# Splitting the 8192-byte rows of a weight stream into descriptors of 4096 bytes

## The chip, the cores and the metric

The kernel runs on all 8 cores of one Trainium2 chip in a single launch. The cores don't talk to each other: each of four groups of 64 positions belongs to two cores, and each of the two computes one half of the output columns. The metric is the device time of the slowest core, in microseconds (us), as the median over several runs.

## What is computed

One layer of a decoder trunk over 256 positions of width 1024, all in 32-bit floats. A conditioning vector makes six shift, scale and gate vectors (a product with a 1024x6144 matrix). The layer is a normalized and modulated attention with three branches (compressed, selected and windowed keys; with 256 positions the last two see every causal block), then a SwiGLU of hidden width 2816. Cut to its frame:

```python
c_act = jax.nn.silu(c)
mod = c_act @ ada_w[i] + ada_b[i]
sh_m, sc_m, g_m, sh_f, sc_f, g_f = jnp.split(mod, N_MOD, axis=-1)
h = modulate(rms_norm(x, norm_mix_w[i]), sh_m, sc_m)
y = nsa_mixer(h, ...)                      # projections 1024 x 2608, attention, output 1024 x 1024
x = x + (g_m[:, None, :] * y).astype(x.dtype)
h = modulate(rms_norm(x, norm_ffn_w[i]), sh_f, sc_f)
x = x + (g_f[:, None, :] * swiglu(h, w_gate, w_up, w_down)).astype(x.dtype)
```

What matters for this change is only how much weight data this takes and how it comes in: each core reads some 70 MB of weights and uses every byte once.

## The kernel before, in words

**One stream.** The host lays out every weight that a core needs in one tensor in device memory, `stream`, of 128 rows (one for each SBUF partition) and some 134,500 columns of 4 bytes. `stream_plan` (the list `PLAN`) cuts it along the columns into 74 tiles in the order of their use: 63 wide tiles of 2048 columns (8192 bytes in each partition, 1 MiB in all), one of 384 columns (`gates`), and at the very end ten narrow ones of 512 columns (`down_end`, 2048 bytes in each partition, 256 KiB in all). The order is: the first modulation (`mix`) between the key and value projections (`ck`, `v`), then `ffn_mod`, `q`, `cw1`, `gates`, `gm`, `w_out`, then three rounds of `gate` and `up` for the SwiGLU with `gf` behind the first, and the `down` tiles.

**One ring.** The tiles go into a ring of 14 slots (`ring`, 8192 bytes in each partition and slot). SyncE (SP) does nothing but issue them in order, at line 301. From the 15th tile on it waits before each issue until the tile 14 places earlier has been used: the semaphores `used` and `v_used` are raised by TensorE (PE) at the last matmul that reads a tile, `mod_used` by VectorE (DVE) at the modulation (line 532). Each slot has a semaphore of its own, `slot_in`, that each of the 16 DMA engines raises by one when its share of a tile has landed; PE (`arrived`) and DVE (`modulate`) wait for all 16.

**Other transfers.** Half of `x` (4096 bytes in each partition) goes out on SP ahead of the stream (line 289); the other half and a small table (968 bytes in each partition) are issued by ScalarE (ACT) on a queue of its own. The result, 1024 bytes in each partition, is the last issue of SP (line 303), behind the last two instructions of DVE (lines 721 and 722).

**Consumers.** The matmuls of lines 737 (64-position operands: `q`, `w_out`, the SwiGLU) and 761 (the key and value projections of all positions) and the custom multiply-and-sum of line 532 (the modulations) read the ring. The attention proper, between `cw1` and `w_out`, reads nothing of it but its DVE modulations (`ffn_mod`, `gm`). The last stretch of the kernel is the ten narrow tiles, the matmuls on them and the residual.

The whole of the code that the change touches is this loop:

```python
for n, (name, j, width) in enumerate(PLAN):
    if n >= NSLOT:
        ...
    at = STREAM_AT[n]
    sp.dma_start(ring[:, n % NSLOT, 0:width], dram["stream"][:, at:at + width]).then_inc(slot_in[n % NSLOT], 16)
```

Of the kernel before, what the change touches and what calls it, by code (L numbers as in the profile page):

```python
# [49 lines left out]
NFB = FT // P  # L50
SLOT = 2048
NSLOT = 14
NDOWN = 3
NDOWN_END = 2 * NFB - 4 * NDOWN

# [15 lines left out]
def stream_plan():  # L71
# [15 lines left out]
    for r, n in enumerate(ROUNDS):  # L87
# [3 lines left out]
        plan += [("gf", j, 2048) for j in range(2)] if r == 0 else []  # L91
    plan += [("down", n, 2048) for n in range(1, NDOWN)] + [("down_end", n, 512) for n in range(NDOWN_END)]
    return plan
# [21 lines left out]
def trunk_kernel(nc, dram):  # L115
    with ExitStack() as ctx:
        def sem(name):
            return ctx.enter_context(nc.semaphore(name))
# [17 lines left out]
        def sb(name, shape):  # L136
            return at(name, shape, region(sized(shape)))

        ring = sb("ring", [P, NSLOT, SLOT])
        small = sb("small", [P, NSMALL])  # L140
# [85 lines left out]
        small_in, x_in = sem("small_in"), [sem("x_in0"), sem("x_in1")]  # L226
        slot_in = [sem(f"slot_in{i}") for i in range(NSLOT)]
        used, v_used, mod_used, out_ready, out_done = (sem(n) for n in ("used", "v_used", "mod_used", "out_ready", "out_done"))
# [32 lines left out]
        def weights_of(name, n):  # L261

            return ring[:, TILE_AT[name, n] % NSLOT, 0:PLAN[TILE_AT[name, n]][2]]

        def done(name):

            return max(at_n for (n, _), at_n in USED_AT.items() if n == name) + 1
# [19 lines left out]
        @block.sync  # L287
        def _(sp):
            sp.dma_start(x_nat[:, 0, :], dram["x_nat"][0:P, :]).then_inc(x_in[0], 16)
            for n, (name, j, width) in enumerate(PLAN):  # L290
                if n >= NSLOT:

                    before = PLAN[n - NSLOT][0:2]
                    if before[0] == "v":
                        sp.wait_ge(v_used, before[1] + 1)
                    elif before[0] in MODS:
                        sp.wait_ge(mod_used, MOD_AT[before] + 1)
                    else:
                        sp.wait_ge(used, USED_AT[before] + 1)
                at = STREAM_AT[n]  # L300
                sp.dma_start(ring[:, n % NSLOT, 0:width], dram["stream"][:, at:at + width]).then_inc(slot_in[n % NSLOT], 16)  # L301
            sp.wait_ge(out_ready, 1)
            sp.dma_start(dram["result"], out_sb[:]).then_inc(out_done, 16)
            sp.wait_ge(out_done, 16)
# [420 lines left out]
        def _(pe):  # L725
# [261 lines left out]
            def down(name, tile, c):  # L987

                w = arrived(name, tile)
                for kk in range(w.shape[1] // 512):  # L990
                    pe.wait_ge(actT_ready, sum(c // 2 >= sum(ROUNDS[:r + 1]) // P for r in range(len(ROUNDS))) + 1)
                    last = col_tiles(bank[7], actT[:, c // 2, (c % 2) * TQ:(c % 2 + 1) * TQ], w[:, kk * 512:(kk + 1) * 512],
                                     c == 0, c == 2 * NFB - 1)
                    c += 1
                last.then_inc(used, 1)
                return c
# [26 lines left out]

            for name, n in [("down", n) for n in range(1, NDOWN)] + [("down_end", n) for n in range(NDOWN_END)]:
                chunk = down(name, n, chunk)
# [3 lines left out]
def lay_out(inputs):  # L1029
# [4 lines left out]
    def tiles(w, per):  # L1034

        k = w.shape[0] // P
        return np.ascontiguousarray(w.reshape(k // per, per, P, -1).transpose(0, 2, 1, 3).reshape(k // per, P, -1))
# [21 lines left out]
    for half in range(HALVES):  # L1059
# [22 lines left out]
        down = a["ffn_w_down"][0][f_rows][:, own]  # L1082
        m["down"], m["down_end"] = tiles(down[0:4 * NDOWN * P], 4), tiles(down[4 * NDOWN * P:], 1)
        m["x_nat"] = np.ascontiguousarray(a["x"][0][:, order])
# [36 lines left out]
```

## Time and profile before

| | |
|---|---|
| median of 2 runs | 223.85 us (223.35 to 224.35) |
| the profiled execution | 222.61 us |
| its span, first to last instruction, slowest core | 220.9 us |
| spans of the eight cores | 219.1 to 220.9 us |
| moved by DMA on the slowest core | 70.33 MB, 11,243 packets, 318 GB/s over the span |
| queue of SP (q1) | 69.54 MB, 94.4% of the time of 16 DMA engines |
| TensorE busy | 164.6 us, 75% |

The page of a profile tells of one core, the slowest. Busy times are per engine; the DMA share is the mean over the core's 16 DMA engines. A packet is what one descriptor moves in one go: the 63 wide tiles make 63 x 128 = 8064 packets of 8192 bytes, the narrow ones 1280 of 2048 bytes, and each transfer adds 16 tiny ones that raise its semaphore. The execution took 222.61 us, 1.7 us more than its span, and 1.2 us less than the median of the runs.

### The profile page before, as it was taken

To read this page: it belongs to the slowest core of one execution; us is meant where nothing else is said; L and a number is where in the kernel's file an instruction comes from. 1 tells how busy PE (TensorE), PEld (TensorE's weight loads), DVE (VectorE), ACT (ScalarE), POOL (GpSimd) and SP (SyncE) were. 2 spreads that over 40 slices of the span, in tenths; PEclk is the share of its full clock that TensorE was granted. 3 is DMA by queue.
4 is the path that set the end of the run, shared out by engine and by line. 5 is a ranking of instruction groups with operands and counts; after the bars stand their busy time and mean duration, and the time that the engine had idled before them with its cause. 6 is when DMAs were issued, how large, how long until landed. Compare 5 with 4: busy or idle time off the path is not lost.

```text
span 220.9 us, 2064 instructions; the slowest of 8 cores (219.1 to 220.9 us)
## 1 busy us (share of the span) xinstructions
PE 164.6 (75%) x745; PEld 74.3 (34%) x745; DVE 103.0 (47%) x228; ACT 38.8 (18%) x98; POOL 29.3 (13%) x52
## 2 busy tenths in 40 slices
PE   0629999999999469597559992999197746676683
PEld 0204444444424169362125431332122113132331
DVE  0257948195596948349998964101900101010101
ACT  2221000000070103153888111110000100010000
POOL 7057000029905020000000000000000000000000
PEclk9999999999999958758997997599979999999999
DMA  7899999999999999999999999999999999999971
GB/s 192 252 326 335 340 335 325 340 337 325 329 332 346 316 353 329 320 344 341 334 323 337 344 329 340 334 297 332 328 355 329 323 340 344 338 343 341 312 259 35
DMA packets 11243, 70.33 MB, mean 318 GB/s; under 512 B 1248, under 2 KB 1632, under 8 KB 3168
## 3 DMA queue, kind: packets, MB, share of 16 engines
q1 hardware_dynamic: 10944, 69.54, 94.4%
q10 hardware_dynamic: 288, 0.65, 1.0%
q8 instruction: 6, 0.10, 0.2%
q14 instruction: 5, 0.04, 0.1%
HBM read 70.05 MB, written 0.13 MB: 318 GB/s over the span
## 4 chain that ended last, share of the span: by engine, by line
DMA 67%; PE 16%; DVE 7%; SPq 4%; ACT 4%; issue 1%; POOL 0%; DVEq 0%
DMA ring<-stream 67%; DVE ring L532 4%; SPq L301 4%; PE bank L737 3%; PE bank L835 3%; PE bank L879 3%; PE bank L902 3%; ACT prob L426 1%; ACT pt L439 1%; ACT prob L433 1%; DVE prob L645 1%; PE bank L857 1%; PE bank L928 1%; PE bank L905 1%; PE bank L890 0%
## 5 line engine op out<-in xcount | busy, mean ns | idle before, releaser
L532 DVE CUSTOM_DVE_ANT_0 ring<-ring,c_all,small 128x1024 f32<-128x1024 f32 x44 | 55.2, 1291 | 29.0 <-DMA ring<-stream 28.8
L737 PE MATMUL bank<-ring,h2T 128*64 128x512 f32 (+1 forms) x192 | 44.4, 604 | 13.2 <-DMA ring<-stream 12.6
L761 PE MATMUL bank<-ring,hT 128*128 128x512 f32 x96 | 42.4, 592 | 0.0
L737 PEld LDWEIGHTS bank<-ring,h2T 128*64 128x64 f32 x192 | 14.2, 146 | 41.1 <-DMA ring<-stream 21.4
L761 PEld LDWEIGHTS bank<-ring,hT 128*128 128x128 f32 x96 | 17.7, 190 | 19.6 <-issue 19.6
L345 POOL TENSOR_TENSOR root<-var,minus_half 128x2 f32<-128x2 f32 (+4 forms) x5 | 6.4, 1277 | 77.9 <-DVE var L693 44.2
L737 PE MATMUL bank<-ring,actT 128*64 128x256 f32 x88 | 11.6, 390 | 2.6 <-DMA ring<-stream 1.9
L365 POOL TENSOR_SCALAR bias<-dist,small 128x256 f32<-128x256 f32 x8 | 9.2, 1156 | 27.2 <-PE bank L755 27.2
L879 PE MATMUL bank<-kT,qz 128*128 128x512 f32 x16 | 11.8, 859 | 1.1 <-DVE negmax L645 1.1
L710 DVE SCALAR_TENSOR_TENSOR sg<-th,bank 128x512 f32<-128x512 f32 (+1 forms) x3 | 1.9, 642 | 22.6 <-ACT th L485 22.6
L485 ACT ACTIVATE th<-bank 128x512 f32<-128x512 f32 (+1 forms) x3 | 1.7, 561 | 54.5 <-PE bank L737 54.5
L715 DVE SCALAR_TENSOR_TENSOR act_f<-sg,bank 128x512 f32<-128x512 f32 (+1 forms) x3 | 1.9, 644 | 19.9 <-PE bank L737 19.8
L426 ACT ACTIVATE prob<-prob,negmax 128x256 f32<-128x256 f32 x16 | 8.0, 499 | 10.8 <-DVE negmax L645 10.8
L835 PE MATMUL bank<-ring,blocks 128*64 128x128 f32 x64 | 6.4, 391 | 4.4 <-DMA ring<-stream 4.4
L744 PE MATMUL bank<-c_diag,ones 128*128 128x512 f32 x4 | 3.8, 1094 | 7.7 <-DVE c_diag L513 7.7
L395 ACT ACTIVATE kcv<-bank 128x1024 f32<-128x1024 f32 x2 | 1.9, 1023 | 40.6 <-PE bank L761 40.6
L585 DVE TENSOR_TENSOR blocks<-bank,small 64x512 f32<-64x512 f32 (+1 forms) x8 | 7.8, 980 | 1.7 <-PE bank L811 1.6
L737 PE MATMUL bank<-ring,hT 128*64 128x512 f32 x32 | 7.7, 605 | 1.1 <-DMA ring<-stream 1.1
L737 PEld LDWEIGHTS bank<-ring,actT 128*64 128x64 f32 x88 | 5.5, 136 | 8.7 <-DMA ring<-stream 5.8
L835 PEld LDWEIGHTS bank<-ring,blocks 128*64 128x64 f32 x64 | 6.1, 213 | 5.2 <-DVE blocks L585 5.2
L645 DVE CUSTOM_DVE_ANT_0 prob<-bank,bias 128x256 f32<-128x256 f32 x16 | 6.2, 423 | 3.5 <-PE bank L879 3.4
L890 PE MATMUL bank<-ident,prob 128*128 128x128 f32 x32 | 4.8, 276 | 3.6 <-ACT pt L439 3.6
(164 smaller groups left out, 152.6 us busy)
## 6 DMA issues: line engine op xcount, KB each, us to landing
ring<-stream SPq DMA_DIRECT2D x63, 1024.0 KB, 31.4
ring<-stream SPq DMA_DIRECT2D x10, 256.0 KB, 21.3
x_nat<-x_nat SPq DMA_DIRECT2D x1, 512.0 KB, 4.6
x_nat<-x_nat ACTq DMA_DIRECT2D x1, 512.0 KB, 11.0
ring<-stream SPq DMA_DIRECT2D x1, 192.0 KB, 28.4
result<-out_sb SPq DMA_DIRECT2D x1, 128.0 KB, 1.9
small<-small ACTq DMA_DIRECT2D x1, 121.0 KB, 4.8
```

Of the source, the lines that this page charges most:

```text
L301: sp.dma_start(ring[:, n % NSLOT, 0:width], dram["stream"][:, at:at + width]).then_inc(slot_in[n % NSLOT], 16)
L345: g.tensor_tensor(root[0:parts, w], var[0:parts, w], minus_half[0:parts, 0:w.stop - w.start], ALU.pow).then_inc(root_ready, 1)
L365: g.tensor_scalar(bias[:, m, :], dist[:], slope, None, ALU.mult)
L426: s.activation(prob[:, m % 4, br, :], prob[:, m % 4, br, :], ACT.Exp, bias=negmax[:, m, br:br + 1], scale=-1.0, accum_out=den[:, m, br:br ...
L532: ins = v.tensor_tensor_reduce(part, part, c_all[:], 1.0, small[:, bias_at + a:bias_at + a + 1], ALU.mult, ALU.add, out[:, a:a + 1])
L585: last = v.tensor_tensor(dst, src, spread(spread(pos, 1, count), 1, G), ALU.add)
L645: v.tensor_tensor_reduce(prob[:, m % 4, br, :], bank[S_BANK[m % 2]][:, br * SEQ:(br + 1) * SEQ], bias[:, m, :], 1.0, HUGE, ALU.add, ALU.mi ...
L737: ins = t.matmul(out[TQ * ct:TQ * ct + TQ, 0:n], lhs, rhs[:, ct * n:(ct + 1) * n], start=first, stop=last)
L761: last = t.matmul(bank[banks[tt]][:, :], hT[:, k, tt * P:(tt + 1) * P], w, start=(k == 0), stop=(k == KD - 1))
L835: ins = t.matmul(bank[5][TQ * kv:TQ * kv + TQ, 0:P], blocks[:, kv, l, :], w1[kv][:, l * P:(l + 1) * P], start=(l == 0), stop=(l == STRIDE ...
L879: t.matmul(bank[S_BANK[m % 2]][:, :], qz[:, hp, i, :], kT[:, i // 2].rearrange("p b n -> p (b n)"), start=True, stop=True).then_inc(s_read ...
L902: t.matmul(o[DK * hp:DK * hp + DK, 0:2 * P], v_nat[:, kt, br, g0:g0 + DK], pt[:, pr, hp, 2 * br + kt].rearrange("p i n -> p (i n)"), start ...
```

## The change

Every transfer of the stream is issued with a bound of 4096 bytes on one descriptor. A wide tile's row of 8192 bytes becomes two descriptors of 4096 bytes that follow each other, so a wide tile has 256 of them in place of 128, 16 on each DMA engine in place of 8. Narrow tiles and `gates` have rows under 4096 bytes and stay as they are, as do the transfers of `x`, the table and the result. Addresses, bytes, order, waits and semaphores are the same.

```diff
 SLOT = 2048
 NSLOT = 14
+PIECE = 4096
...
                 at = STREAM_AT[n]
-                sp.dma_start(ring[:, n % NSLOT, 0:width], dram["stream"][:, at:at + width]).then_inc(slot_in[n % NSLOT], 16)
+                sp.dma_start(ring[:, n % NSLOT, 0:width], dram["stream"][:, at:at + width], max_dma_last_dim=PIECE).then_inc(
+                    slot_in[n % NSLOT], 16)
```

## Rows read from the trace of the kernel before

**Rows 1.** The page: busy time, and the DMA lines of the 40 slices

```profile
PE 164.6 (75%) x745; PEld 74.3 (34%) x745; DVE 103.0 (47%) x228; ACT 38.8 (18%) x98; POOL 29.3 (13%) x52
...
DMA  7899999999999999999999999999999999999971
GB/s 192 252 326 335 340 335 325 340 337 325 329 332 346 316 353 329 320 344 341 334 323 337 344 329 340 334 297 332 328 355 329 323 340 344 338 343 341 312 259 35
DMA packets 11243, 70.33 MB, mean 318 GB/s; under 512 B 1248, under 2 KB 1632, under 8 KB 3168
```

**Rows 2.** The chain in order of time: start us, length us, what

```profile
5.70 0.67 SPq L301
6.41 3.78 SPq L301
10.23 33.15 DMA ring<-stream
...
128.18 28.08 DMA ring<-stream
...
193.61 20.67 DMA ring<-stream
214.32 1.30 PE bank L737 x8
```

**Rows 3.** Waits of the engines, all kernel: us in total, times, longest

```profile
PEld bank L737 <- DMA ring<-stream: 29.8, 26, 2.7
DVE ring L532 <- DMA ring<-stream: 28.8, 7, 14.6
```

**Rows 4.** Waits of the queue on SP: us in total, times, longest

```profile
SPq L301 <- PE bank L737: 40.0, 17, 5.1
SPq L301 <- PE bank L761: 35.0, 4, 12.1
```

**Rows 5.** The page: DMA issues, KB each, median us to landing

```profile
ring<-stream SPq DMA_DIRECT2D x63, 1024.0 KB, 31.4
ring<-stream SPq DMA_DIRECT2D x10, 256.0 KB, 21.3
```

**Rows 6.** DMA issues of 42.3 to 42.6 and 63.8 to 64.1 us

```profile
ring<-stream SPq DMA_DIRECT2D x1, 1024.0 KB, 20.7
...
ring<-stream SPq DMA_DIRECT2D x1, 1024.0 KB, 18.8
```

**Rows 7.** Windows of the wide tiles, lowest and highest of eight cores; last column GB/s

```profile
20.00:200.00 180.00, 144.78 (x644) 66.54 (x642) 93.27 (x211) 33.94 (x90) 17.95 (x23) 0.91 0.99 336
...
20.00:200.00 180.00, 142.40 (x638) 65.07 (x636) 94.75 (x215) 33.66 (x90) 19.67 (x25) 0.91 0.99 334
```

**Rows 8.** Windows of the narrow tiles, 209 to 212 us, cores 0, 1, 3 and 7 of eight

```profile
209.00:212.00 3.00, 2.89 (x28) 1.59 (x24) 0.00 (x0) 0.00 (x0) 0.00 (x0) 1.00 1.02 328
...
209.00:212.00 3.00, 2.96 (x26) 1.40 (x22) 0.00 (x0) 0.00 (x0) 0.00 (x0) 1.00 1.02 347
...
209.00:212.00 3.00, 2.91 (x28) 1.31 (x23) 0.00 (x0) 0.00 (x0) 0.00 (x0) 1.00 1.02 321
...
209.00:212.00 3.00, 2.69 (x24) 1.54 (x24) 0.00 (x0) 0.00 (x0) 0.00 (x0) 1.00 1.01 327
```

**Rows 9.** DMA queues, 60 to 160 us: packets, MB, share of 16 engines

```profile
DMA packets 4679, 33.23 MB, mean 332 GB/s; under 512 B 522, under 2 KB 650, under 8 KB 650
...
q1 hardware_dynamic: 4674, 33.16, 99.0%
```

**Rows 10.** DMA queues, 209 to 212 us: packets, MB, share of 16 engines

```profile
q1 hardware_dynamic: 539, 0.98, 100.7%
```

**Rows 11.** DMA queues, 0 to 12 us: packets, MB, share of 16 engines

```profile
q1 hardware_dynamic: 357, 2.14, 66.7%
q10 hardware_dynamic: 288, 0.65, 18.1%
```

## The prediction

> **What bounds the kernel now.** I began with the page's strip of 40 slices [rows 1]. The DMA digit is 7, 8 and then 9 in every slice up to the last two, and the rate beside it stands between about 300 and 355 GB/s all along, in attention too, where no matmul reads weights. TensorE is busy 75% of the span and has low slices while DMA has none. So the 16 DMA engines never run out of work after the start: the time is the ramp, plus the bytes of the stream over its rate, plus a tail.
>
> Then the chain of waits in order of time [rows 2]. It gives most of the span to DMA, in pieces of 20 to 33 us, and hangs each of them on an issue by SP. Read with care: one wide tile doesn't take 33 us. The piece is the time from issue to landing, and nearly all of it is queueing behind earlier tiles [rows 5]. At 335 GB/s a tile of 1,048,576 bytes takes 3.13 us, so a median of 31.4 us from issue to landing means ten tiles in flight. The compute pieces in the chain are there because an issue waits for a slot; they cost time only if the queue runs dry meanwhile. The longest such wait is 12.1 us [rows 4], and the tile issued at its end (42.4 us) still needs 20.7 us to land, the next such one (63.9 us) 18.8 us [rows 6]: six tiles are still ahead in the queue. It doesn't run dry. The engines that wait for the stream are TensorE (29.8 us at line 737) and VectorE (28.8 us at line 532) [rows 3]: consumers starved by the rate, not the reverse.
>
> The tail: the wait for the stream that the chain names last ends at 214.32 us [rows 2], 6.6 us before the span's end. In it lie the last matmuls, two VectorE instructions and the result's transfer. None of this is touched.
>
> So one number decides: the rate of the stream. The wide tiles are 63 x 1,048,576 bytes = 66.06 MB, which at 335 GB/s take 197.2 us. Each per cent of rate on them is 2.0 us.
>
> **The change part by part.**
>
> *Twice the descriptors of a wide tile.* 8064 packets become 16,128; there are 8064 more boundaries, 504 on each engine. No row shows an 8192-byte row split in two in the steady stream. The nearest rows are the narrow tiles at the end: same tensor, same queue, rows of 2048 bytes, thus three boundaries more for each 8192 bytes, under the same load of all eight cores. I read them in two ways.
>
> By rate: in the window 209 to 212 us the eight cores move 328, 347, 326, 321, 341, 330, 335 and 327 GB/s (the first two, the fourth and the last are shown) [rows 8], mean 332. In 20 to 200 us the wide tiles run at 334 to 336 on all eight, mean 335 [rows 7]. That is 0.9% lower for three boundaries, 0.3% for one, 0.6 us on 197 us.
>
> By packet time: from 60 to 160 us the queue used 99.0% of 16 x 100 us = 1584 us for 33.16 MB, so 8192 bytes take 391 ns of an engine [rows 9]. In the narrow window it used 100.7% of 16 x 3 us = 48.3 us for 0.98 MB, so 2048 bytes take 101 ns and four of them 404 [rows 10]. 13 ns more for three boundaries, 4.3 ns for one: 1.1%, or 2.2 us. (Overlapping packets make the share exceed 100%, so this reading runs high.)
>
> I take +1.0 us, between the two and nearer to the first, since bytes per microsecond are what the kernel pays for. The ends: the slowest narrow core (321, 4.2% under, a third of it 1.4%) gives +2.8 us, the fastest (347, 3.6% over) gives -2.4 us. Nothing excludes a gain, so both ends are kept.
>
> Rows of the very size exist only at the start, in a crowd: up to 12 us ACT's queue, mostly 4096-byte packets, used 18.1% of 192 us for 0.65 MB, 53 ns per 1000 bytes, and SP's, mostly 8192-byte packets, 66.7% for 2.14 MB, 60 ns per 1000 bytes [rows 11]. Small ones don't look dearer side by side. Yet at 53 ns per 1000 bytes two 4096-byte packets take 438 ns against 391 in the steady stream: the far bound of dearness, 12% or 23.7 us, which I keep for a rival.
>
> The Trainium skill (DMA: Bandwidth & Descriptors, Why small descriptors are slow) says that each packet carries a fixed cost of some 3 cycles beside one cycle per 32 bytes. By that, two packets of 4096 bytes take 262 cycles against 259, an estimate of 1.2%; as engine time all on the path it would make 2.3 us, close to the reading by packet time and above the one by rate.
>
> *SP's issues.* One wide issue takes 0.42 to 0.67 us as long as the queue has room (the one at 5.70 us: 0.67) [rows 2]. Doubled at worst, that is 1.3 us against the 3.13 us that a tile takes to move: SP keeps ahead, and it has no other work. Behind it stands only the result's issue, unchanged. Cost 0; the cover is the queue, and if it were gone each issue would show its extra half microsecond, 63 x 0.5 = 32 us, which takes a queue of hardly more than one tile.
>
> *The depth of the queue.* The tenth issue of the stream, at 6.41 us, suddenly takes 3.78 us, and later ones in a row about a tile's time: something holds ten or eleven transfers at most [rows 2, 5]. If it counts descriptors, the room now is about 10 x 9 = 90 for each engine (8 and the semaphore's one), and with 17 a wide tile it holds five. Then a wide tile takes about 5.3 x 3.13 = 17 us from issue to landing, SP stands in its issues instead of in waits for slots, and the stock is 5 tiles, 16 us. That costs nothing: before, each slot was free while six or more tiles were still queued [rows 6], so with five in the queue the slot is free before its turn. Cost 0.
>
> *Start.* ACT's half of `x` shares engines with shorter packets and may land a little earlier. What hangs on it is compute, which is no bound while the stream is never dry. 0.
>
> *Sum.* On the profiled execution: 222.61 + 1.0 = 223.6 us, span 221.9. The median of the runs lies 1.24 us above that execution, so the forecast is 223.85 + 1.0 = 224.9 us.
>
> **The rivals.**
>
> *R1, shorter descriptors stream faster.* I assume, and no row shows, that something shared by cores holds the stream under what 16 engines could move; finer pieces may keep that busier. For it: single slices reach 353 and 355 GB/s [rows 1], and one narrow core 347 [rows 8]. Against: the mean over the narrow ones is no higher than that of the wide. If the wide tiles moved at 347, they would take 190.4 us, 6.8 us less: 217 us; at 355, 186.1 us: 212.7. I give 217 as its time.
> The Trainium skill (DMA: Bandwidth & Descriptors, iDMA fabric) lists about 702 GB/s for two cores of a pair that both load in 4 KiB rows with 1 MiB a transfer, so 351 a core; by it the wide tiles would take 188.2 us, 9.0 less, and the time be 214.8. The trace, at 335 with longer rows and 332 with shorter ones, so far speaks against row size as the reason.
>
> *R2, slower: an engine pauses at each descriptor's end.* Mechanism: the pause comes on top of the wait for memory instead of within it. Place: the 504 new boundaries on each engine. Price: between 4.3 ns [rows 9, 10] and 438 - 391 = 47 ns [rows 9, 11]; I take the geometric middle, 14 ns, 3.6% of 391: +7.1 us, 231 us. It decides (over 2%, 4.5 us) from 2.3%, 9 ns a boundary. Against it: three boundaries together cost 13 ns in the narrow window. For it: that window is short, in a drain.
>
> *R3, nothing is split in effect,* or the packets are joined again: 223.9 us, 8064 packets of 8192 bytes as before. The descriptor of 8192 bytes is now one packet, so the hardware has no smaller unit of its own that would make the change void.
>
> **How the numbers follow.** Forecast (boundaries nearly hidden, 224.9): 0.75, with 221.4 to 226.7 as its own range. R3: 0.08. R1: 0.07. R2: 0.10. A measurement of this kernel can tell about 2%, 4.5 us, from no change. Faster by more: R1 and a sliver of the forecast, 0.08. Slower by more: R2 and a sliver, 0.11. Same: 0.81. The range, 220.9 to 228.0, takes in the ends -2.4 and +2.8 with the scatter of runs, and the near parts of R1 and R2.
>
> **What would show it.** The page should count some 19,300 packets (11,243 + 8064), those under 8 KB some 19,300 as well. The window 20 to 200 us should show a DMA share of 0.99 and 332 to 336 GB/s; under 327 means R2, over 342 R1. 8192 bytes should take 392 to 396 ns of an engine. The median landing time of wide tiles tells of the depth: 17 us if it is counted in descriptors, 31 if in transfers; either way no dip of the DMA digit. SP's waits for slots shrink in the first case. The tail from the last landing stays 6.6 us. The forecast is wrong if the rate of the stream moves by over 2%, or if a slice in the middle shows engines idle, which would say that a shallower queue runs dry after all.

## The result, and the profile after

| | before | after |
|---|---|---|
| median of the runs | 223.49 us (10 runs) | 227.59 us (11 runs) |
| profiled execution | 222.61 us | 227.80 us |
| its span, slowest core | 220.9 us | 226.1 us |

The changed kernel takes 1.0192 times as long, with a 95% interval of 1.0167 to 1.0217: 4.1 us more, where 1.0 was forecast. The time lies in the range (220.9 to 228.0), the sign is as forecast, the size is four times too small.

The page of the kernel after, its DMA strip, its packets, SP's queue and the landing of wide tiles (against [rows 1] and [rows 5]):

```profile
DMA  5999999999999999999999999999999999999991
GB/s 129 287 306 334 321 341 323 337 336 309 303 333 336 325 320 341 329 328 274 337 328 338 336 330 338 332 261 300 337 335 335 341 328 345 338 287 326 320 294 46
DMA packets 19307, 70.33 MB, mean 311 GB/s; under 512 B 1248, under 2 KB 1632, under 8 KB 19296
...
q1 hardware_dynamic: 19008, 69.54, 95.1%
...
ring<-stream SPq DMA_DIRECT2D x63, 1024.0 KB, 23.1
```

19,307 packets, as counted ahead. The DMA digit still is 9 everywhere after the start: the engines did not run dry. But the rate has holes that it had not before: 309 and 303 in the 10th and 11th slice, 274 in the 19th, 261 in the 27th, 287 in the 36th. They are some 48 us apart. Ordinary slices are where they were.

The same by windows, laid on those holes and between them, on core 1, the slowest (last column GB/s, before it the DMA share; [rows 7] has the level before):

```profile
20.00:50.00 30.00, 30.00 (x75) 13.69 (x74) 18.02 (x34) 0.49 (x2) 1.04 (x3) 0.94 1.00 333
53.00:63.00 10.00, 10.00 (x27) 4.57 (x26) 6.59 (x15) 0.00 (x0) 8.48 (x12) 1.00 0.99 305
66.00:98.00 32.00, 23.53 (x170) 15.20 (x166) 21.43 (x46) 5.92 (x17) 5.12 (x3) 0.80 1.00 330
101.00:111.00 10.00, 6.73 (x24) 2.92 (x22) 9.62 (x38) 6.21 (x20) 0.00 (x0) 0.84 0.99 292
115.00:145.00 30.00, 22.30 (x118) 10.24 (x120) 19.40 (x42) 9.41 (x26) 0.55 (x1) 0.89 1.00 335
149.00:159.00 10.00, 6.64 (x32) 2.17 (x28) 2.50 (x4) 0.41 (x1) 0.00 (x0) 1.00 0.99 276
162.00:194.00 32.00, 21.90 (x100) 7.58 (x100) 3.25 (x7) 1.45 (x3) 0.00 (x0) 0.92 1.00 336
197.00:206.00 9.00, 5.77 (x34) 2.45 (x36) 0.55 (x1) 1.09 (x2) 0.00 (x0) 1.00 0.98 301
```

Read every second line. In the holes the core moves 305, 292, 276 and 301 GB/s at a DMA share of 0.98 to 0.99: the engines are not idle, their packets take longer on average. Not every packet does. In the packet records of all eight cores the median 4096-byte packet takes 159 ns in the first hole and 159 ns between 66 and 98 us; packets of more than twice that are 13% in the hole and 9% between. Between the holes it moves 330 to 336. Over all eight cores the means are 302, 304, 304 and 312 in the holes, and 333, 331, 331 and 333 between. In the kernel before, the same eight windows have means of 335, 334, 339 and 332 where the holes are now, and 336, 333, 335 and 335 between.

The two signs that the prediction named, the window 20 to 200 us on core 1 and SP's queue from 60 to 160 us:

```profile
20.00:200.00 180.00, 142.34 (x618) 65.16 (x616) 93.26 (x211) 33.36 (x90) 18.18 (x22) 0.89 1.00 326
...
q1 hardware_dynamic: 8455, 32.25, 99.4%
```

The eight cores move 326 to 328 GB/s here, mean 327, where the prediction expected 332 to 336 and called less than 327 the sign of R2. And 99.4% of 1600 us for 32.25 MB are 404 ns of an engine for 8192 bytes, where it expected 392 to 396.

The sum from these means: the holes lose (331 - 302) + (331 - 304) + (331 - 304) over 10 us each and (331 - 312) over 9 us, as a share of 331, 3.0 us. The rest of the stream is 0.8% slower (332 against 335), 1.6 us of 197. The profiled spans differ by 5.2 us; the two parts make 4.6. The remaining 0.6 us wasn't traced.

SP's waits for slots, against [rows 4]:

```profile
SPq L302 <- PE bank L739: 36.7, 14, 5.4
...
SPq L302 <- PE bank L763: 10.3, 4, 5.3
```

They shrink (35.0 us to 10.3 at the projections), since SP now stands inside its issues instead: six issues in the first 32 us on core 1 take 2.6 to 3.5 us each.

### The profile page after: what moved, and what is told of

The parts are those of the page before. It is cut to its first block, busy times and chain, and to the rows that moved or that the text cites. A ratio compares the mean times of both kernels' runs of the same rounds, so it can differ in the third digit from the quotient of the medians.

```text
span 226.1 us, 2064 instructions; the slowest of 8 cores (223.9 to 226.1 us)
## 1 busy us (share of the span) xinstructions
PE 167.3 (74%) x745; PEld 75.1 (33%) x745; DVE 103.0 (46%) x228; ACT 38.7 (17%) x98; POOL 29.5 (13%) x52
## 2 busy tenths in 40 slices
DMA packets 19307, 70.33 MB, mean 311 GB/s; under 512 B 1248, under 2 KB 1632, under 8 KB 19296
## 4 chain that ended last, share of the span: by engine, by line
DMA 48%; issue 21%; SPq 15%; PE 12%; DVE 2%; ACT 0%; POOLq 0%; POOL 0%; DVEq 0%
DMA ring<-stream 48%; SPq L302 15%; PE bank L739 8%; PE bank L837 3%; DVE ring L534 1%; PE bank L859 1%; PE bank L847 0%; PE bank L961 0%; POOLq L117 0%; POOL root L347 0%; DVE xn_own L697 0%; PE bank L853 0%; DVE mixed L723 0%; ACT kc_nat L423 0%; DVE out_sb L724 0%
## 5 line engine op out<-in xcount | busy, mean ns | idle before, releaser
L763 PE MATMUL bank<-ring,hT 128*128 128x512 f32 x96 | 44.2, 613 | 0.0
L763 PEld LDWEIGHTS bank<-ring,hT 128*128 128x128 f32 x96 | 18.5, 199 | 20.7 <-issue 20.7
L739 PE MATMUL bank<-ring,actT 128*64 128x256 f32 x88 | 12.1, 393 | 3.1 <-DMA ring<-stream 1.7
L881 PE MATMUL bank<-kT,qz 128*128 128x512 f32 x16 | 12.8, 921 | 0.9 <-DVE negmax L647 0.9
L367 POOL TENSOR_SCALAR bias<-dist,small 128x256 f32<-128x256 f32 x8 | 8.5, 1067 | 28.9 <-PE bank L757 28.9
L837 PE MATMUL bank<-ring,blocks 128*64 128x128 f32 x64 | 5.9, 371 | 4.6 <-DMA ring<-stream 4.6
L397 ACT ACTIVATE kcv<-bank 128x1024 f32<-128x1024 f32 x2 | 1.9, 1024 | 42.7 <-PE bank L763 42.7
L892 PE MATMUL bank<-ident,prob 128*128 128x128 f32 x32 | 5.5, 301 | 3.3 <-ACT pt L441 3.2
## 6 DMA issues: line engine op xcount, KB each, us to landing
ring<-stream SPq DMA_DIRECT2D x63, 1024.0 KB, 23.1
x_nat<-x_nat ACTq DMA_DIRECT2D x1, 512.0 KB, 10.3
```

The lines of the kernel that those rows point to most:

```text
L367: g.tensor_scalar(bias[:, m, :], dist[:], slope, None, ALU.mult)
L739: ins = t.matmul(out[TQ * ct:TQ * ct + TQ, 0:n], lhs, rhs[:, ct * n:(ct + 1) * n], start=first, stop=last)
L763: last = t.matmul(bank[banks[tt]][:, :], hT[:, k, tt * P:(tt + 1) * P], w, start=(k == 0), stop=(k == KD - 1))
L837: ins = t.matmul(bank[5][TQ * kv:TQ * kv + TQ, 0:P], blocks[:, kv, l, :], w1[kv][:, l * P:(l + 1) * P], start=(l == 0), stop=(l == STRIDE ...
L881: t.matmul(bank[S_BANK[m % 2]][:, :], qz[:, hp, i, :], kT[:, i // 2].rearrange("p b n -> p (b n)"), start=True, stop=True).then_inc(s_read ...
L892: last = t.transpose(bank[PT_BANK[m % 2]][:, to:to + P], prob[:, m % 4, br, kt * P:(kt + 1) * P], ident[:])
```

## The experiments

My theories at this point: *boundary* (each added descriptor costs, everywhere alike), *depth* (the queue holds fewer tiles: the landing time fell from 31.4 to 23.1 us, so from ten in flight to seven), *place* (the holes belong to addresses or times), and *wrap*. The last comes from counting: an engine gets 9 descriptors for a tile before (8 of data, one for the semaphore), 17 after, and 256 / 17 = 15.06 tiles of 3.15 us are 47 us, the distance of the holes. The name is mine; that a ring of 256 entries turns over there is a guess, the period is what the runs test.

The trace of the changed kernel already ties the holes to this count. On core 1 SP's queue has moved 4087 packets by 54 us and 8171 by 101.6 us; divided by 16 engines these are 255 and 511 descriptors. On average over the cores the counts 256, 512, 768 and 1024 are passed at 54.0, 101.6, 150.4 and 198.6 us, just where the rate begins to fall: in steps of 3 us the first low means are 292 from 54, 288 from 102, 278 from 150 and 301 from 198 us.

In these sessions the kernel before takes 221.1 to 221.4 us, 2 us less than above, so presumably on other chips; each ratio is to the kernel before measured beside it. piece2048, cap7, two_transfers and late_half shared one chip; after_again, cut_cap4, piece1024 and pairs16k a second; early_half, five_on_act and pairs16k_5 a third.

**Rows of 2048 bytes** (piece2048).

```diff
-PIECE = 4096
+PIECE = 2048
```

> Rows cut to 2048 bytes: 32 descriptors and one for the semaphore for each wide tile and engine, 33 in place of 17. Theory boundary: each of the 3 x 504 added boundaries of an engine costs the 8.1 ns that 4.1 us over 504 come to, +12.3 us, 236 us, rate lower everywhere alike. Theory wrap (a slow stretch of about 0.9 us each time the count of an engine's descriptors on this queue passes a multiple of 256, and about 1 us for the rest): (9 + 63 x 33 + 99) / 256 = 8 stretches, 24 us apart, near tiles 7, 15, 23, 30, 38, +7 us from them and +2 to 3 us from boundaries, 233 us. Theory depth: fewer tiles in flight again (4 to 5) and more than +4 us, evenly spread.

Measured: 235.09 us, ratio 1.0618 (1.0583 to 1.0652), +14.0 us. Its page, rate by slices and packets:

```profile
GB/s 132 280 324 343 340 260 311 326 339 317 250 330 342 330 252 321 340 330 278 294 328 323 345 269 303 331 344 274 300 342 333 334 223 314 349 335 277 295 329 64
DMA packets 35435, 70.33 MB, mean 301 GB/s; under 512 B 1248, under 2 KB 1632, under 8 KB 35424
```

Low slices (260, 250, 252, 278, 269, 274, 223, 277) now return every four to five slices of 5.8 us, 31 slices for seven steps, some 26 us: half the distance. By windows on core 0, a hole and a stretch between in turn:

```profile
31.00:40.00 9.00, 9.00 (x25) 4.17 (x24) 6.80 (x13) 0.00 (x0) 0.00 (x0) 1.00 0.97 271
43.00:55.00 12.00, 10.08 (x26) 4.44 (x25) 6.52 (x12) 0.00 (x0) 5.40 (x7) 1.00 1.02 335
58.00:67.00 9.00, 7.97 (x24) 3.47 (x25) 7.72 (x19) 3.38 (x6) 3.62 (x6) 1.00 1.00 274
70.00:81.00 11.00, 7.22 (x40) 2.88 (x36) 8.86 (x10) 0.60 (x1) 1.90 (x1) 0.99 1.03 334
```

Eight-core means: 274, 280, 286 and 288 in the first four holes (of 9, 9, 9 and 10 us), 332, 333, 333 and 328 behind them. So eight holes of 1.4 us each (their loss against 331.5) make 11.0 us, and the rest, 331.5 against the 337 that the kernel with the capped queue (next) shows there, 1.6% or 3.2 us for three boundaries. Together 14.2. The spacing halves with the doubled count. *Boundary* alone doesn't make holes; its total, 12.3, comes near because the holes too grow with the number of descriptors. *Wrap* had the places right and the size too small: 9 to 10 us were expected of it, with 0.9 us a hole.

**The depth of the queue** (cap7), on the kernel before.

```diff
+                if n >= 7:
+                    sp.wait_ge(slot_in[(n - 7) % NSLOT], 16 * ((n - 7) // NSLOT + 1))
                 at = STREAM_AT[n]
```

> The kernel before with 8192-byte rows, but SP waits until the tile seven places earlier has landed: at most seven in flight, the depth that the changed kernel shows. Theory depth: the shallower queue is what costs, so +4 us, 227.5 us. Boundary, wrap and place: no change, 223.5 to 224 us, median landing about 22 us.

Measured: 220.84 us, ratio 0.9988 (0.9967 to 1.0008): the same. Landing time and windows where the holes would be:

```profile
ring<-stream SPq DMA_DIRECT2D x63, 1024.0 KB, 21.7
```
```profile
53.00:63.00 10.00, 10.00 (x27) 4.57 (x26) 7.90 (x18) 1.02 (x2) 6.12 (x8) 1.00 0.99 342
101.00:111.00 10.00, 6.88 (x23) 3.08 (x21) 9.76 (x35) 8.11 (x25) 0.00 (x0) 0.83 0.99 324
149.00:159.00 10.00, 5.72 (x28) 2.19 (x26) 6.57 (x11) 0.00 (x0) 0.00 (x0) 0.86 1.00 337
```

With seven tiles in flight and 8192-byte rows there is neither a loss nor a hole (eight-core means 341, 336, 341). *Depth* falls. Between those windows its means are 334 to 339, on average 337, the yardstick for these sessions (for the runs on the other two chips it is one from another chip).

**Two transfers for a tile** (two_transfers): left and right half of each wide tile, each of 128 rows of 4096 bytes; consumers wait for 32 instead of 16.

```diff
...
-                sp.dma_start(ring[:, n % NSLOT, 0:width], dram["stream"][:, at:at + width]).then_inc(slot_in[n % NSLOT], 16)
+                step = HALF if width == 2048 else width
+                for c in range(0, width, step):
+                    sp.dma_start(ring[:, n % NSLOT, c:c + step], dram["stream"][:, at + c:at + c + step]).then_inc(slot_in[n % NSLOT], 16)
...
```

> Each wide tile goes out as two transfers of 128 rows of 4096 bytes, left half then right half: 16 data descriptors and two for the semaphore, 18 in place of 17, and never two of the same row in sequence. Theory wrap: stretches where (256 k - 9) / 18 lands, tiles 13.7, 27.9, 42.1 and 56.4, so near 52, 98, 142 and 187 us, 3 to 4 us of them, and +4 to 5 us in all. Theory boundary: +4 us, no stretches. Theory pair (the cost comes from two descriptors of one row in sequence): no change, 223.5 us.

Measured: 227.25 us, ratio 1.0265 (1.0225 to 1.0306), +6.1 us. Windows of core 5, hole and between in turn:

```profile
50.00:60.00 10.00, 10.00 (x26) 4.56 (x25) 5.46 (x12) 0.00 (x0) 9.25 (x12) 1.00 1.00 306
62.00:90.00 28.00, 22.96 (x159) 13.93 (x157) 23.05 (x40) 6.12 (x11) 5.06 (x4) 0.88 1.00 333
141.00:151.00 10.00, 10.00 (x40) 3.41 (x38) 0.00 (x0) 0.73 (x2) 0.00 (x0) 0.82 1.02 316
154.00:183.00 29.00, 18.41 (x80) 5.65 (x76) 7.26 (x12) 1.45 (x3) 0.00 (x0) 0.94 1.01 335
```

The holes come where the count of 18 puts them (eight-core means 313, 320, 317 and 319 at 50, 94, 141 and 186 us; 330 to 333 between 62 and 183 us). The count of 1024 is reached at 187 us here and at 196 us in the changed kernel on these chips, and the fourth hole moves with it, which speaks against *place*. Two descriptors of one row in sequence are not the cause of the holes, and the split costs more, not less, this way. The loss lies elsewhere here, though: against 331 the four holes make 1.7 us, and the rest, 331 against 337, 3.5 us. Why two transfers a tile cost that much between the holes wasn't tested.

**Only the later tiles, only the earlier tiles** (late_half, early_half).

```diff
-... max_dma_last_dim=PIECE).then_inc(
+... max_dma_last_dim=PIECE if n >= 37 else SLOT * 4).then_inc(     # late_half; n < 37 in early_half
```

> Only tiles 37 to 73 are cut to 4096 bytes, the earlier ones keep 8192. Up to tile 36 each takes 9 descriptors of an engine: 9 + 37 x 9 = 342, then 17. Theory wrap: counts 512 and 768 fall into tiles 47 and 62, so slow stretches near 157 us and 204 us, about +1.8 us plus 0.5. Theory place (the stretches belong to addresses or to times of the kernel): they stay near 150 and 198 us (tiles 45 and 60). Theory boundary: 27 wide tiles, 216 boundaries, +1.8 us without stretches. Nothing slow before 125 us by any of them.

> Only tiles 0 to 36 are cut to 4096 bytes. Wrap: full stretches at tiles 15 and 30 (56 and 104 us), then 630 descriptors are counted and each tile takes 9 again, so 768 falls near tile 52 (172 us) among 8192-byte rows, where it should hardly show; nothing at 45 and 60. Time: this and the late half, which measured +1.8 us, should together give the +4.1 us of the whole, so +2.3 us.

late_half: 222.96 us, ratio 1.0073 (1.005 to 1.0095). early_half: 223.22 us, ratio 1.0088 (1.0067 to 1.0108). First the windows of late_half, core 0:

```profile
20.00:120.00 100.00, 86.01 (x366) 44.58 (x366) 73.69 (x174) 27.85 (x76) 16.54 (x21) 0.91 1.00 338
147.00:152.00 5.00, 5.00 (x24) 1.54 (x20) 2.06 (x3) 0.00 (x0) 0.00 (x0) 1.00 1.01 342
153.00:161.00 8.00, 4.81 (x22) 1.79 (x24) 4.08 (x7) 0.00 (x0) 0.00 (x0) 0.79 0.99 328
163.00:192.00 29.00, 18.31 (x94) 6.13 (x92) 1.37 (x2) 1.45 (x3) 0.00 (x0) 1.00 1.00 334
```

Untouched up to 120 us. At 147 to 152 us, where the whole split has its third hole, the eight-core mean is 333; from 153 to 161 us, where the count reaches 512, it is 324, and 320 from 198 to 206. The windows of cap7 have 345 and 338 at 147 to 152 and 153 to 161 us, and the changed kernel on its two chips 301 and 309 at 147 to 152. So the hole moved with the count, against *place*; the step is small, 4 to 7 us, and the 320 from 198 us on proves little, as cap7 has 325 there. The hole is also shallower than in the whole split, which I can't explain. Now early_half, core 0:

```profile
53.00:63.00 10.00, 10.00 (x27) 4.57 (x26) 6.99 (x17) 0.20 (x1) 8.50 (x12) 1.00 0.99 301
66.00:98.00 32.00, 25.08 (x174) 16.14 (x172) 22.74 (x55) 7.38 (x23) 5.12 (x3) 0.84 0.99 333
101.00:111.00 10.00, 6.79 (x22) 2.93 (x21) 9.76 (x34) 7.81 (x24) 0.00 (x0) 0.83 0.98 318
149.00:159.00 10.00, 2.42 (x12) 0.49 (x8) 5.27 (x10) 0.00 (x0) 0.00 (x0) 0.86 0.99 338
```

Holes at the first two places (means 306 and 313), none at the third (337). One more shows at 169 to 175 us (mean 318, against 334 over 162 to 194 us), where the count reaches 768 among rows of 8192 bytes; it should hardly have shown. One dip is weak evidence: the kernel before has a mean of 326 at 72 to 78 us, where no multiple of 256 falls. And where its own count passes 256 and 512, at 92 and 181 us, the next 10 us have means of 339 and 339, no hole at all. The halves add up to 1.6% where the whole has 1.8% (next).

**The changed kernel in these sessions, and with a short queue** (after_again, cut_cap4).

> The changed kernel once more, on the chip of the others of this batch, as their yardstick. Wrap: slow stretches again near tiles 15, 30, 45 and 60 (56, 104, 152 and 200 us) and 1 to 1.3% less time per tile lost elsewhere at most; ratio to the kernel before 1.015 to 1.022.

after_again: 225.15 us, ratio 1.018 (1.0157 to 1.0203). Its eight-core means are 302, 307, 315 and 313 in the four holes and 336 to 338 between, against 337 in cap7: here the holes are 3.2 us (worked out as above, against 336.6) of the 4.1, the boundaries 0.1%, 0.2 us; 0.7 us are left over. As cap7 ran on another chip, the split between boundaries and remainder is rough.

```diff
+                if 4 <= n < 64:
+                    sp.wait_ge(slot_in[(n - 4) % NSLOT], 16 * ((n - 4) // NSLOT + 1))
                 at = STREAM_AT[n]
```

> The changed kernel, but SP issues a wide tile only when the tile four places earlier has landed: at most four tiles, 68 descriptors of an engine, are queued, and SP is never held up inside an issue. If the stretches come from a full queue (about 7 tiles, 119 descriptors) at the point of the wrap, they vanish and 3 us come back: 1.005 of the kernel before. If the wrap itself costs, they stay and the time is that of the changed kernel. If four tiles are too few (some engines run dry), the time is longer and the DMA share falls under 0.99.

cut_cap4: 225.37 us, ratio 1.0188 (1.0165 to 1.021). Landing time and windows of core 0:

```profile
ring<-stream SPq DMA_DIRECT2D x63, 1024.0 KB, 12.5
```
```profile
53.00:63.00 10.00, 10.00 (x27) 4.57 (x26) 6.70 (x17) 0.55 (x1) 6.61 (x10) 1.00 0.99 297
66.00:98.00 32.00, 24.77 (x170) 16.63 (x167) 21.68 (x50) 6.72 (x20) 5.12 (x3) 0.79 1.00 335
101.00:111.00 10.00, 5.75 (x27) 3.11 (x28) 9.76 (x32) 6.27 (x19) 0.00 (x0) 0.98 0.99 301
```

Four tiles in flight (12.5 us to land) change nothing: the holes stay. They don't need a full queue. And four are enough: the DMA share stays at 0.99 and 1.00 in these windows.

**Five tiles on ScalarE's queue** (five_on_act), with the split.

```diff
+            for n in ON_ACT:
+                at = STREAM_AT[n]
+                act.dma_start(ring[:, n, 0:SLOT], dram["stream"][:, at:at + SLOT], max_dma_last_dim=PIECE).then_inc(slot_in[n], 16)
...
             for n, (name, j, width) in enumerate(PLAN):
+                if n in ON_ACT:
+                    continue
```

with ON_ACT = (1, 3, 5, 7, 9).

> The changed kernel with tiles 1, 3, 5, 7 and 9 issued by ScalarE at the start, on its own queue; SP's queue then carries 85 descriptors of an engine fewer. Wrap, counted per queue: the stretches move from tiles 15, 30, 45, 60 to 20, 35, 50 and 65, where tiles are narrow already: near 71, 119 and 167 us, three full ones instead of four, 0.5 to 1 us less than the changed kernel. Wrap, counted per engine over all queues: they stay at 15, 30, 45, 60. Place or time: they stay too. ScalarE starts its own work some 4 us later; if the stream ever waits for that, up to +2 us.

Measured: 225.76 us, ratio 1.0193 (1.0172 to 1.0215): my time was missed, and the holes stayed. Core 4:

```profile
53.00:63.00 10.00, 10.00 (x27) 4.58 (x27) 5.49 (x15) 0.00 (x0) 8.36 (x12) 1.00 0.99 305
66.00:98.00 32.00, 25.28 (x177) 16.61 (x173) 22.52 (x49) 7.57 (x22) 5.12 (x3) 0.80 0.99 333
101.00:111.00 10.00, 5.84 (x23) 2.56 (x22) 9.66 (x34) 6.29 (x20) 0.00 (x0) 0.94 1.00 315
162.00:194.00 32.00, 21.36 (x102) 6.81 (x98) 1.37 (x2) 1.45 (x3) 0.00 (x0) 0.98 1.00 335
```

The means are 316, 314, 323 and 325 at the old four places, 333 to 338 between. So the count isn't one of SP's queue alone: that passes 256, 512 and 768 at 70, 117 and 165 us here, and the 10 us windows at 66, 114 and 162 us have means of 335, 336 and 335. The places fit a count in which the 85 descriptors of ScalarE's five tiles are added to SP's. But the 18 that ScalarE's queue carries for `x` and the table in every kernel don't show in it, as the holes of the changed kernel begin at 256 of SP's own. What exactly is counted stays open; nor is it explained why the holes are shallower here.

**Rows of 1024 bytes** (piece1024), PIECE = 1024.

> Rows cut to 1024 bytes: 65 descriptors of an engine for a wide tile, 16 multiples of 256, 3.9 tiles or 12 to 13 us apart. The step from 8192 to 4096 cost 4.1 us and to 2048 14.0 us. Boundary alone, at 9.3 ns (14.0 us over 1512): 3528 boundaries, +33 us. Wrap: the stretches with 4096 were near 1 us each, with 2048 near 1.6; if a stretch is a fixed number of descriptors served late by a fixed time, 16 stretches of 1.6 to 2 us, +26 to 32 us, and 3 to 6 us for boundaries, 250 to 258 us. The two agree in the time and differ in the trace: at 12 us spacing the wrap shows as tile intervals that swing, 3.2 to over 4 us.

Measured: 254.26 us, ratio 1.1505 (1.1473 to 1.1537), +33.2 us. Its rate from 60 to 160 us in columns of 2.5 us, core 1:

```profile
GB/s 335 282 202 308 305 299 320 238 275 264 326 288 332 213 261 282 309 301 337 230 265 281 305 328 297 248 254 291 317 320 295 223 292 304 314 340 219 254 300 304
DMA packets 28420, 28.64 MB, mean 286 GB/s; under 512 B 449, under 2 KB 28415, under 8 KB 28415
```

Lows at columns 3, 8, 14, 20, 26, 32 and 37 (202, 238, 213, 230, 248, 223, 219): 34 columns for six steps, 14 us apart, as 65 descriptors a tile demand (256 / 65 = 3.9 tiles, at 286 GB/s 3.7 us each). The swing that was expected is there, and so is the total. Here the count is sharpest. By SP's packets divided by 16, averaged over the cores and over all turns of 256 from 256 to 3840, the eight stretches of 32 descriptors behind a multiple of 256 move 246, 222, 285, 295, 306, 323, 332 and 329 GB/s. The rate falls at the multiple and recovers over most of the turn. The kernel before, treated alike from 64 to 576, stays at 330 to 338.

**The other way, 16,384-byte rows** (pairs16k): 28 pairs of tiles in neighbouring slots as one transfer each; SP waits for both slots, consumers of both tiles for one semaphore.

```diff
...
+                if pair:
+                    width = 2 * SLOT
+                to = ring[:, n % NSLOT:n % NSLOT + 2, :].rearrange("p s n -> p (s n)") if pair else ring[:, n % NSLOT, 0:width]
+                sp.dma_start(to, dram["stream"][:, at:at + width]).then_inc(slot_in[n % NSLOT], 16)
...
```

> 28 pairs of wide tiles that are neighbours in the ring, from tile 6 on, each go out as one transfer of 128 rows of 16,384 bytes: 9 descriptors of an engine for two tiles in place of 18. Boundary: 28 x 8 = 224 boundaries fewer, -1.8 us at 8.1 ns. Wrap: the kernel before passes two multiples of 256, this one one; at 0.1 to 0.2 us each (their size with 8192-byte rows) and 0.2% per boundary, -0.3 to -0.8 us. Against both: each first tile of a pair lands up to 3 us later, which costs where VectorE or TensorE live from hand to mouth: 0 to +2 us if the stream ever waits for them.

> The kernel with 28 pairs of tiles as transfers of 16,384-byte rows, measured again with more rounds for a narrower interval: 0.9972 of the kernel before within 0.0015, so 0.3% faster.

Measured: 220.38 us, ratio 0.9972 (0.9954 to 0.9989), and again 220.44 us, 0.9958 (0.9941 to 0.9975). Packets, landing, and two windows of core 0:

```profile
DMA packets 7210, 70.32 MB, mean 322 GB/s; under 512 B 800, under 2 KB 1184, under 8 KB 2720
...
ring<-stream SPq DMA_DIRECT2D x28, 2048.0 KB, 30.2
```
```profile
20.00:50.00 30.00, 28.17 (x75) 12.56 (x74) 17.64 (x34) 0.54 (x2) 0.88 (x3) 1.00 1.00 344
66.00:98.00 32.00, 25.29 (x176) 16.13 (x173) 22.58 (x50) 7.97 (x23) 5.12 (x3) 0.82 0.99 339
```

The eight-core means of these two windows are 341 and 339, and in the second run, on another chip, 339 and 337, against 339 and 336 in cap7; over 20 to 200 us they are 340 in both runs against 338. Fewer descriptors help a little: 0.3 to 0.4% under the kernel before, 0.6 and 0.9 us, about what *wrap* expected and half of *boundary*'s 1.8. It is the fastest of all the kernels here.

## Why the prediction was right in sign and wrong in size

1. *What bounds the kernel: the rate of the stream.* Held. The DMA share is 0.98 to 1.00 in the windows of the changed kernel, and 2.4% of rate (327 against 335 over 20 to 200 us) went with 4.1 us of the median and 5.2 of the span, about the 2 us foretold for each per cent.
2. *Twice the descriptors, +1.0 us.* This is the term that was mis-sized: the whole took 4.1 us. Its idea, a small even cost at each boundary, is right for the stretches between the holes: 0.8% in the first session, 0.1% in the later ones, 1.6 and 0.2 us, around the forecast's 1.0. That 1.0 lies between the two is luck as much as insight. What it lacked are the holes, 3.0 and 3.2 us. With them the rate from 20 to 200 us fell by 2.4%, more than the 2% at which the prediction called itself wrong. The step that failed is the reading of the narrow tiles [rows 8, 10]: I took a window of 3 us as the price of boundaries, and the ends of the range from its scatter over cores. All ten narrow tiles together hold 90 descriptors of an engine; a cost that comes once in 256 can't be priced there. The strip of the page [rows 1] gave no warning either: with 8192-byte rows it has one low slice (297, the 27th), at no multiple of 256, and 344 and 341, then 344 and 338, in the slices behind the counts 256 (92 us) and 512 (181 us).
   Between the holes a boundary costs 0.1 to 0.8% of the rate, where the estimate from the Trainium skill (DMA: Bandwidth & Descriptors, Why small descriptors are slow), every cycle of it on the path, was 1.2%. The measurement decides: less than the rule between the holes, and more (1.9%) in all because of them.
3. *SP's issues and a shallower queue cost nothing.* Held, and shown by cap7 and cut_cap4. The depth itself was off: I foretold five tiles and 17 us to land if descriptors are counted; it is seven (7 x 17 = 119) and 23.1 us. A pure count of descriptors, from about 90, doesn't fit both.
4. *Start and tail.* Both held. The strips begin differently (129 and 287 GB/s against 192 and 252), but they are of core 1 and core 5: over the first 12 us the means of all eight cores are 220 and 221 GB/s. The tail from the last wait for the stream (219.68 us) is 6.4 us against 6.6.
5. *The rivals.* R1 (shorter rows stream faster) is refuted in every dose, as time over the kernel before grows with each cut: 16,384, 8192, 4096, 2048 and 1024 bytes give 0.997, 1, 1.018, 1.062 and 1.151. Over windows of 30 us and more the cores' mean was never above 341 GB/s in any dose, and with 4096-byte rows never above 339. Half of the about 702 GB/s that the Trainium skill (DMA: Bandwidth & Descriptors, iDMA fabric) lists for both cores of a pair in 4 KiB rows, an estimate of 351 a core, is not reached by this stream. R2 (a pause at each descriptor's end, 231 us) named the right side, and its sign, a rate under 327, was met on the edge (326 to 328). But its mechanism isn't the one found: a pause at each end makes no holes 48 us apart, and between them there is hardly any. R3 (nothing is split) fell with the count of packets.

Shown: with rows cut inside one transfer, most of the time is lost in holes whose place follows the number of descriptors, at multiples of 256 for an engine, with four counts a tile (17, 18, 33 and 65) and one small shift of the count; neither depth of queue nor address nor order within a row makes them. Argued only: that something is reused or fetched anew at each turn of 256. Not settled: why the kernel before, which passes 256 and 512 too, shows no hole there, why the holes of late_half and five_on_act are weaker, what costs two_transfers 3.5 us between its holes, and what exactly is counted.

## What to carry to other kernels

Where DMA bounds a kernel, keep descriptors long: cutting rows that are already long costs rate and wins nothing, and joining neighbouring tiles into longer rows may give a few tenths of a per cent. Before you price an edit by a neighbouring stretch of the trace, ask whether that stretch is long enough to hold a whole period of whatever may repeat; 3 us of a 220 us stream are not. And read a rate strip for its holes as well as its level: the ordinary slice hardly moved here, and four holes carried more than half of the loss.

## What the runs showed of the hardware that I had not expected

- The rate of a saturated stream falls for 8 to 10 us by 6 to 10% with 4096-byte rows (changed kernel, both chips) and by 13 to 17% with 2048-byte rows each time an engine has taken 256 descriptors, with the DMA share at 0.97 and more in the changed kernel. The median packet is no slower; more of them are long.
- Neighbouring cores fall together: in the third hole of the changed kernel cores 0 to 7 moved 270, 276, 330, 329, 304, 304, 306 and 311 GB/s. Against their 334 and 335 just before, cores 0 and 1 lost 19 and 18%; cores 2 and 3, at 329 and 327 before, lost nothing.
- The queue holds about ten tiles of 9 descriptors, seven of 17 (23.1 us to land), and with 33 a tile the landing time is 17.7 us. That fits neither a fixed count of tiles nor one of descriptors.
- The same two kernels were 2.1 to 2.4 us faster in the later sessions, with the same ratio (1.018 against 1.019).
